# A decoder block on eight cores: masks, decay, identity and own rows made on chip, and three transfers issued from other places

## What was changed

- The identity, the same-token mask, the causal mask, the decay, the counting row and the ones-and-zeros matrices that pick the core's own tokens are made from two GpSimd counts and 20 columns per partition (`own_in`), which also hold c. `keep_in`, `c_cols` and the mask and decay columns of `tables` are no longer loaded; `tables` goes from 1,088 to 384 columns.
- The core's own rotary rows come from four matmuls on `tab`, and its own rows of x from eight matmuls on the last 32 columns of `h`; ScalarE copies both out of PSUM. `x_rows` is no longer loaded.
- SyncE issues `own_in` and then the stream. ScalarE issues x.
- `keys` lies in the memory of `h`, and ScalarE issues its load once the projection `gr` is made.

The diff, cut to its core (the places that only rename an operand are left out):

```diff
-KEEP = dict(ident=(0, P), same_token=(P, 2 * P), half=(2 * P, 2 * P + 2), quarter=(2 * P + 2, 2 * P + 6),
-            iota=(2 * P + 6, 2 * P + 6 + PTOP))
-KEEP_W = 2 * P + 6 + PTOP
-TAB = dict(causal=(0, 256), decay=(256, 512), att=(512, 640), ret=(640, 896), att_own=(896, 960), ret_own=(960, 1088))
-TAB_W = 1088
+OWN = dict(c=(0, 8), half=(8, 10), quarter=(10, 14), row=(14, 15), token_of=(15, 16), token=(16, 17), decay=(17, 18),
+           row_of_chunk=(18, 20))
+OWN_W = 20
+TAB = dict(att=(0, 128), ret=(128, 384))
+TAB_W = 384
+OWN_TAB = dict(att=(0, 64), ret=(64, 192))
 KIWI = ATT_D + ATT_H
...
-        keys = sb("keys", 2 * PEER_H, NKEYS)
-        keep = sb("keep", KEEP_W)
-        tab = sb("tab", TAB_W)
+        own = sb("own", OWN_W)
+        key_at, token_at = sb("key_at", T), sb("token_at", P)
+        ident, same_token = sb("ident", P), sb("same_token", P)
+        token_row = sb("token_row", TC, P)
+        causal, decay, distance = sb("causal", T), sb("decay", T), sb("distance", T)
+        tab, own_tab = sb("tab", TAB_W), sb("own_tab", 192)
         rows = sb("rows", DQ)
         kiwi = sb("kiwi", KC, KIWI)
...
+        keys = h[:].rearrange("p k t -> p (k t)")[:, 0:2 * PEER_H * NKEYS].rearrange("p (a n) -> p a n", n=NKEYS)
+
...
-            sp.dma_start(c_col[:], c_cols).then_inc(c_loaded, 16)
-            sp.dma_start(keep[:], keep_in).then_inc(keep_loaded, 16)
-            sp.dma_start(h[:], xT).then_inc(x_loaded, 16)
+            sp.dma_start(own[:], own_in).then_inc(own_loaded, 16)
             for n in range(N_UNITS):
                 if n >= RING:
 
                     sp.wait_ge(*used(n - RING))
                 if n == FIRST_UNIT["in", "qi"]:
                     sp.dma_start(tab[:], tables).then_inc(tab_loaded, 16)
-                if n == FIRST_UNIT["in", "va"]:
-                    sp.dma_start(x_own[:], x_rows).then_inc(x_own_loaded, 16)
-                if n == FIRST_UNIT["pq", 0]:
-                    sp.dma_start(keys[:], keys_in).then_inc(keys_loaded, 16)
                 sp.dma_start(unit(n)[:], stream[n]).then_inc(slot_loaded[n % RING], 16)
...
+            pool.iota(key_at[:], [[1, T]], base=0, channel_multiplier=0, allow_small_or_imprecise_dtypes=True
+                      ).then_inc(counted, 1)
+            pool.iota(token_at[:], [[0, G], [1, TO]], base=0, channel_multiplier=0, allow_small_or_imprecise_dtypes=True
+                      ).then_inc(counted, 1)
             pool.memset(rows[:], 0.0).then_inc(rows_cleared, 1)
...
-            e.wait_ge(c_loaded, 16)
-            e.activation(c_tmp[:], c_col[:], ACT.Exp, scale=-1.0).then_inc(c_exp, 1)
+            e.dma_start(h[:], xT).then_inc(x_loaded, 16)
+            e.wait_ge(own_loaded, 16)
+            e.activation(c_tmp[:], owned("c"), ACT.Exp, scale=-1.0).then_inc(c_exp, 1)
+            e.wait_ge(distance_ready, 1)
+            e.activation(decay[:], distance[:], ACT.Exp, scale=owned("decay")).then_inc(decay_exp, 1)
             e.wait_ge(c_spread, 1)
             copy(c_row[:], ps[:, C_ROW[0]:C_ROW[0] + 2, :].rearrange("p a n -> p (a n)"), c_row_copied)
             e.wait_ge(x_loaded, 16)
             for i in range(2):
                 half = slice(i * KC // 2, (i + 1) * KC // 2)
                 e.activation(squares[:, half, :], h[:, half, :], ACT.Square).then_inc(squared, 1)
+            e.wait_ge(x_own_ready, 1)
+            copy(x_own[:], ps[:, X_OWN, 0:DQ], x_own_copied)
...
+            e.wait_ge(own_tab_ready, 1)
+            copy(own_tab[:], ps[:, OWN_ROWS, 0:192], own_tab_copied)
...
             e.wait_ge(*made(("in", "gr")))
+            e.dma_start(keys, keys_in).then_inc(keys_loaded, 16)
...
             e.memset(mean_w[:], 1.0 / D).then_inc(means_ready, 1)
+            e.wait_ge(own_loaded, 16)
+            e.wait_ge(counted, 2)
+            e.tensor_scalar(ident[:], key_at[:, 0:P], owned("row"), None, ALU.is_equal).then_inc(ident_ready, 1)
+            e.tensor_scalar(distance[:], key_at[:], owned("token"), None, ALU.subtract).then_inc(distance_ready, 1)
+            link(e.tensor_scalar(same_token[:], token_at[:], owned("token_of"), None, ALU.is_equal))
             e.wait_ge(c_exp, 1)
             link(e.tensor_scalar(c_tmp[:], c_tmp[:], 1.0, None, ALU.add))
             link(e.reciprocal(c_tmp[:], c_tmp[:]))
-            e.tensor_tensor(c_col[:], c_col[:], c_tmp[:], ALU.mult).then_inc(c_ready, 1)
-            e.wait_ge(keep_loaded, 16)
+            e.tensor_tensor(c_col[:], owned("c"), c_tmp[:], ALU.mult).then_inc(c_ready, 1)
             for dq in range(G):
-                e.tensor_scalar(spread_w[:, dq, :], same_token, kept("quarter")[:, dq:dq + 1], None, ALU.mult)
+                e.tensor_scalar(spread_w[:, dq, :], same_token[:], owned("quarter")[:, dq:dq + 1], None, ALU.mult)
+            for c in range(TC):
+                last = e.tensor_scalar(token_row[:, c, :], token_at[:], owned("row_of_chunk")[:, c:c + 1], None, ALU.is_equal)
+            last.then_inc(token_rows_ready, 1)
+            e.tensor_scalar(causal[:], key_at[:], owned("token"), NEG, ALU.is_gt, ALU.mult)
+            e.wait_ge(distance_ready, 1)
+            e.wait_ge(decay_exp, 1)
+            e.scalar_tensor_tensor(out=decay[:], in0=distance[:], scalar=0.0, in1=decay[:], op0=ALU.is_le, op1=ALU.mult)
...
+            e.wait_ge(x_own_ready, 1)
             link(e.tensor_tensor(h[:], h[:], rstd[:, None, :].to_broadcast([P, KC, TE]), ALU.mult))
...
                 rotate(pairs(q_rot[w][:], n, 64 // n), pairs(ps[:, Q[w], 0:P], n, 64 // n),
-                       tb("ret_own" if w == "qr" else "att_own"), n, 64 // n, q_rotated[w])
+                       own_tb("ret" if w == "qr" else "att"), n, 64 // n, q_rotated[w])
...
+            e.wait_ge(own_tab_copied, 1)
             rotate_query("qi")
...
-            link(e.tensor_tensor(isc[:], ps[:, ISC, 0:T], tb("causal"), ALU.add))
+            link(e.tensor_tensor(isc[:], ps[:, ISC, 0:T], causal[:], ALU.add))
...
-            link(e.tensor_tensor(mask[:], mask[:], tb("causal"), ALU.add))
+            link(e.tensor_tensor(mask[:], mask[:], causal[:], ALU.add))
...
-            e.tensor_tensor(inner[:], ps[:, INNER, 0:T], tb("decay"), ALU.mult).then_inc(inner_decayed, 1)
+            e.scalar_tensor_tensor(out=inner[:], in0=ps[:, INNER, 0:T], scalar=float(RET_D) ** -0.5, in1=decay[:],
+                                   op0=ALU.mult, op1=ALU.mult).then_inc(inner_decayed, 1)
...
-            e.wait_ge(x_own_loaded, 16)
+            e.wait_ge(x_own_copied, 1)
...
-            e.wait_ge(keep_loaded, 16)
+            e.wait_ge(ident_ready, 1)
             e.wait_ge(c_ready, 1)
             spread_columns(c_col, P, lambda k: ps[:, C_ROW[k // 4], P * (k % 4):P * (k % 4) + P]).then_inc(c_spread, 1)
 
+            e.wait_ge(x_loaded, 16)
+            for k in range(KC):
+                last = e.matmul(ps[quarter(k // 2), X_OWN, P * (k % 2):P * (k % 2) + P], h[:, k, T:TE], ident[:], start=True, stop=True)
+            last.then_inc(x_own_ready, 1)
...
+            e.wait_ge(tab_loaded, 16)
+            e.wait_ge(token_rows_ready, 1)
+            e.wait_ge(c_row_copied, 1)
+            for name, (first, end) in OWN_TAB.items():
+                for c in range(TC):
+                    at = (end - first) * c
+                    last = e.matmul(ps[:, OWN_ROWS, first:end], token_row[:, c, :], tb(name)[:, at:at + end - first],
+                                    start=(c == 0), stop=(c == TC - 1))
+            last.then_inc(own_tab_ready, 1)
...
+    p = np.arange(P)
+    same = [p[:, None] // 64 == np.arange(2)[None, :], p[:, None] // TO == np.arange(G)[None, :], p[:, None], p[:, None] % TO]
     out = []
     for core in range(CORES):
-        mine = TO * core + np.arange(TO)
-        diff = mine[:, None] - np.arange(T)[None, :]
-        causal = np.tile(np.where(diff >= 0, 0.0, NEG), (G, 1))
-        decay = np.concatenate([np.where(diff >= 0, np.exp(g * np.maximum(diff, 0)), 0.0) * RET_D ** -0.5 for g in log_g])
-        out.append(np.concatenate([causal, decay, keys(cs_att), keys(cs_ret), np.tile(cs_att[mine], (G, 1)),
-                                   np.tile(cs_ret[mine], (G, 1))], axis=1).astype(np.float32))
-    p = np.arange(P)
-    keep = np.concatenate([np.eye(P), p[:, None] % TO == p[None, :] % TO, p[:, None] // 64 == np.arange(2)[None, :],
-                           p[:, None] // TO == np.arange(G)[None, :], np.tile(np.arange(PTOP), (P, 1))],
-                          axis=1).astype(np.float32)
-    return out, np.ascontiguousarray(keep)
+        first = TO * core
+        out.append(np.concatenate([*same, first + p[:, None] % TO, -log_g[p // TO, None],
+                                   p[:, None] + P * np.arange(TC)[None, :] - first], axis=1).astype(np.float32))
+    return out, np.concatenate([keys(cs_att), keys(cs_ret)], axis=1)
...
-        "c_cols": columns(c[0]),
-        "keep_in": keep,
+        "tables": tables,
...
-            "tables": own_tables[core],
```

(56 more changed lines are left out.)

## The computation

```python
mod = silu(c) @ w_ada + b_ada                      # 6 x 1024 modulation values
sh_m, sc_m, gt_m, sh_f, sc_f, gt_f = split(mod)
h = rmsnorm(x, norm_mix_g) * (1 + sc_m) + sh_m
qa, ka, va, qi, ki, wi, qr, kr, vr, gr = split(h @ w_in)
qa, ka, qi, ki = (rotate(v, rope) for v in (qa, ka, qi, ki))
# indexer: causal scores, 64 best keys of each query, then 8 heads x 64 of attention on them
iscore = where(s <= t, sum_h wi[t, h] * relu(qi[t, h] . ki[s] * 64 ** -0.5), -inf)
att = softmax_over(top_64(iscore), qa . ka * 64 ** -0.5) @ va
# retention, 4 heads x 128, decay of head h: g_h = 1 - 2 ** (-5 - h)
inner[t, s] = (rotate(qr)[t] . rotate(kr)[s]) * 128 ** -0.5 * (g_h ** (t - s) if s <= t else 0)
ret = silu(gr) * groupnorm(inner @ vr)
x = x + gt_m * (concat(att, ret) @ w_out)
h = rmsnorm(x, norm_ffn_g) * (1 + sc_f) + sh_f
# PEER: 8 heads, 2 x 128 sub-keys, 16 of 16,384 experts per head and token
qry = h @ w_pq
e, gate = top_16_products(qry . sub_keys)
x = x + gt_f * sum_e(gate_e * gelu(u_emb[e] . h) * v_emb[e])
return rmsnorm(x, norm_final_g)
```

## Baseline

| What | Value |
|---|---|
| time, median of 3 runs | 289.05 us (288.53 to 290.25) |
| profiled execution: its own time | 288.18 us |
| profiled execution: span of the slowest core (5) | 286.4 us |
| spans of the eight cores | 284.1 to 286.4 us |
| busy: TensorE, VectorE, ScalarE, GpSimd | 169.5, 135.6, 37.0, 42.1 us |
| moved by DMA | 91.84 MB, mean 321 GB/s |
| share of the chain of waits that is DMA | 66% |

### Profiler output for the unedited kernel

How to read it: one execution, slowest core, us unless ns; L and a number is a source line. 1 busy time by engine, 2 the same in 40 slices (tenths; PEclk the granted TensorE clock), 3 DMA queues, 4 the chain that set the end, 5 groups by cost and what they waited for, 6 DMA issues and landing times.

```text
span 286.4 us, 3492 instructions; the slowest of 8 cores (284.1 to 286.4 us)
## 1 busy us (share of the span) xinstructions
PE 169.5 (59%) x1399; PEld 80.9 (28%) x1399; DVE 135.6 (47%) x349; ACT 37.0 (13%) x91; POOL 42.1 (15%) x44
## 2 busy tenths in 40 slices
PE   3594489985999999947384552444233333333443
PEld 3361156434543464434151311211000000000000
DVE  2024023099944984725200580877445444544752
ACT  2610030000104010204020101321000000000020
POOL 3000000000000000000000074215535334700000
PEclk9999658998999999989877755758555555555555
DMA  7999999999999999999999999999999999999950
GB/s 154 321 341 330 346 342 331 344 347 330 346 336 339 323 347 318 349 334 350 336 341 342 316 343 332 334 351 332 330 347 339 340 335 342 311 350 332 307 222 19
DMA packets 13839, 91.84 MB, mean 321 GB/s; under 512 B 1696, under 2 KB 2096, under 8 KB 3328
## 3 DMA queue, kind: packets, MB, share of 16 engines
q1 hardware_dynamic: 8496, 57.72, 60.0%
q0 software_dynamic: 5328, 33.90, 35.1%
HBM read 91.49 MB, written 0.13 MB: 320 GB/s over the span
## 4 chain that ended last, share of the span: by engine, by line
DMA 66%; PE 13%; DVE 7%; issue 6%; SPq 5%; POOL 1%; POOLq 1%; ACT 0%; DVEq 0%
DMA ring<-stream 43%; DMA ring<-experts,eid 12%; DMA ring<-experts,half_id 11%; PE ps L767 7%; SPq L293 5%; DVE shared L693 2%; PE ps L757 1%; PE ps L980 1%; POOL ring L321 1%; POOLq L89 1%; PE ps L775 1%; PE ps L953 1%; PE ps L847 1%; PE ps L732 1%; PE ps L966 0%
## 5 line engine op out<-in xcount | busy, mean ns | idle before, releaser
L980 PE MATMUL ps<-ring,lhs 128*32 128x256 f32 x256 | 32.4, 593 | 54.3 <-DVE lhs L684 48.1
L312 POOL DMA_INDIRECT ring<-experts,eid x28 | 30.4, 1086 | 197.7 <-DVE eid L640 161.1
L693 DVE CUSTOM_DVE_ANT_0 shared<-ring,shared 128x1024 f32<-128x1024 f32 x32 | 39.2, 1225 | 38.0 <-DMA ring<-experts,eid 37.1
L767 PE MATMUL ps<-ring,h 128*128 128x512 f32 x128 | 56.3, 595 | 0.0
L767 PEld LDWEIGHTS ps<-ring,h 128*128 128x128 f32 x128 | 23.8, 190 | 28.4 <-issue 28.3
L489 DVE CUSTOM_DVE_ANT_0 ring<-ring,c_row 128x1024 f32<-128x1024 f32 x24 | 28.0, 1219 | 5.1 <-DMA ring<-stream 5.1
L980 PEld LDWEIGHTS ps<-ring,lhs 128*32 128x32 f32 x256 | 7.1, 135 | 79.6 <-issue 71.7
L732 PE MATMUL ps<-ring,c_col 128*32 128x256 f32 x192 | 16.9, 497 | 15.3 <-DMA ring<-stream 15.3
L328 ACT ACTIVATE shared<-ps 128x512 f32<-128x512 f32 (+1 forms) x16 | 7.7, 515 | 73.2 <-PE ps L775 26.1
L953 PE MATMUL ps<-ring,hfT 128*32 128x256 f32 x128 | 11.7, 505 | 8.1 <-DMA ring<-stream 8.1
L418 ACT ACTIVATE gelus<-dots 128x1 f32<-128x1 f32 x32 | 6.4, 202 | 75.0 <-DVE dots L693 72.3
(11 more groups left out here) (186 smaller groups left out, 161.7 us busy)
## 6 DMA issues: line engine op xcount, KB each, us to landing
ring<-stream SPq DMA_DIRECT2D x52, 1024.0 KB, 33.0
h<-xT SPq DMA_DIRECT2D x1, 1152.0 KB, 9.1
keys<-keys_in SPq DMA_DIRECT2D x1, 1024.0 KB, 33.4
tab<-tables SPq DMA_DIRECT2D x1, 544.0 KB, 29.6
ring<-experts,eid POOLq DMA_INDIRECT x28, 35.1
kiwi<-kiwi_in POOLq DMA_DIRECT2D x1, 288.0 KB, 10.7
keep<-keep_in SPq DMA_DIRECT2D x1, 139.0 KB, 3.5
x_own<-x_rows SPq DMA_DIRECT2D x1, 128.0 KB, 31.4
```

What stands on the lines that cost most here:

```text
L312: pool.indirect_dma_start(out=unit(n)[:], out_offset=None, in_=experts, in_offset=bass.IndirectOffsetOnAxis(ap=eid[:, j:j + 1], axis=0)).t ...
L693: e.tensor_tensor_reduce(u_prod, unit(n)[:, 0:D], h_spread, 1.0, 0.0, ALU.mult, ALU.add, dots[:, j:j + 1]).then_inc(dot_ready, 1)
L767: last = e.matmul(ps[:, banks[c], :], h[:, k, P * c:P * c + P], block_w, start=(k == 0), stop=(k == KC - 1))
L980: last = e.matmul(ps[quarter(dq), EXPERTS, 0:DQ], lhs[j % LHS_RING][:], unit(n)[:, first:first + DQ], start=(j == 0), stop=(j == N_GATHERS ...
```

## Timing with the edit

The edit saved 0.65% of the run time.

| | before | changed |
|---|---|---|
| median of 8 runs | 289.33 us (288.53 to 290.64) | 287.32 us (286.6 to 287.98) |
| ratio, with its 95% interval | | 0.9935 (0.9913 to 0.9956) |
| the same pair on a second chip (6 runs of the changed kernel, 29 of before) | 292.69 us | 289.85 us, ratio 0.9903 (0.9872 to 0.9934) |
| spans of the eight cores, profiled execution | 284.1 to 286.4 us | 282.5 to 284.4 us |
| profiled execution: its own time, span of the slowest core | 288.18, 286.4 us | 286.62, 284.4 us |

The kernel is faster by 2.0 us on the first chip and by 2.8 us on the second, where 2.6 us had been forecast.

What follows compares the result with a forecast made beforehand. The prediction took the stream of bytes through the DMA engines to bound the kernel. 1.9 us for bytes and 0.7 us for the start, with nothing for work on chip, gave -2.6 us: 286.5 us, range 285.0 to 288.8.

Steps and rivals of the forecast that it cites:

- 613 KB less: Whole kernel: tables shrink, keep and own rows of x go, own columns are added; 0.628 MB at 337 GB/s saves 1.9 us.
- The start: Head of the stream: one transfer ahead instead of three, x beside it, so the queues fill about 0.7 us sooner.
- the sum of 2.6 us: Whole kernel: the saving from bytes no longer moved plus the earlier filling of the queues, -2.6 us.
- Work made on chip: First 45 us: some twelve VectorE operations, two GpSimd counts, twelve small matmuls while TensorE mostly waits; nothing added to the end.
- x "may land later": Start: x shares the DMA engines with the stream and may land later, within TensorE's slack in the first 45 us.
- The rival: Keys issued near 128 us land about 161.8, 3.3 us after first use; DMA runs dry, 290 us; no chance of its own.

## Review

### Why the prediction was right, and where it was loose

**The main cause: fewer bytes through DMA engines that are busy nearly all the time.** The prediction said that DMA bounds the kernel, and that 613 KB less are worth their time at the middle rate, 1.9 us. That bytes are the cause was shown by putting them back. With 613 KB of zeros loaded again, and all else as changed, the kernel took 292.41 us against 289.85 of the changed one and 292.69 of before: 2.56 of the 2.84 us of gain on that chip are the bytes. With them loaded threefold it took 296.04 us on another chip, where before took 292.77. The 1.255 MB between these two cost 3.73 us of mean span (standard error 0.25 us), which is 336 GB/s, and from 60 to 260 us the cores of both moved 334 to 336; by the medians it was 3.55 us, or 354 GB/s. The first 0.63 MB came out dearer than the 1.88 us that the rate gives: 2.41 us of mean span, with standard errors of 0.24 and 0.15 us for the two means, and 2.56 us in the medians. This half microsecond may be chance, or it may have to do with where the bytes stand, early in the stream; no run parts the two.

**The start: 0.7 us were forecast, and its size is not settled.** The step said that one transfer instead of three ahead of the stream, with x beside it, fills the queues 0.7 us sooner. The order of issue alone, on the old kernel, gave 1.0 us in the medians but 0.35 us in the mean span; x put back on SyncE in the changed kernel cost 0.83 and 0.65 us, with a standard error of 0.33 us for the latter. Yet with the removed bytes loaded again the changed kernel, which has the new start too, was only 0.28 us faster than before in the medians and 0.26 us in the mean span. So the sum of 2.6 us lies near the 2.0 and 2.8 us measured in part by luck: on the second chip it was about 2.6 us of bytes and 0.3 us of all the rest, and not 1.9 and 0.7.

The road of the start was another than the step had as well. The issue moved from 2.12 to 1.18 us, and from 2 to 4 us the slowest core moved 188 instead of 113 GB/s; but from 4 to 8 us it moved less than before (218 and 255 GB/s, where it had been 239 and 323). Part of that comparison is between two kinds of core. In every execution profiled, one core of each neighbouring pair moved more in the first 16 us (the leading core) than the other (the trailing core), and the core with the longest span was a leading one before (247 GB/s) and a trailing one afterwards (245). Role for role the changed kernel's first 16 us were fuller by 13 to 16 GB/s; one profile of the slowest core alone would have shown a start that gives nothing.

The Trainium skill says in "DMA: Bandwidth & Descriptors", section "Issuing engines are not separate DMA queues", that all issuing engines share the same 16 DMA engines, and that issuing from several saves only the time to issue. The traces agree on the rate, 334 to 336 GB/s from 60 to 260 us in every kernel run on the second chip, whichever engine issued x. With x from ScalarE the stream's first issue came at 1.18 instead of 1.66 us, and those 0.48 us are of the size of the 0.65 us of mean span that this order was worth.

**Work made on chip: nothing was put for it, and no run parts it from the rest.** The diff has seven new operations of VectorE, not some twelve. With all of the new work in place and the old bytes moved, the mean span was that of the kernel which had only the order of issue changed (288.82 against 288.73 us), so it costs a few tenths in the span at most, if both kernels' starts are worth the same. The time was 0.73 us longer than that kernel's in the medians (292.41 against 291.68 us), though the two intervals overlap; about 0.4 us of this lies outside the longest span. VectorE starts the new work late, at 6.59 us on the slowest core, but TensorE's first matmuls on the stream began at 19.07 us, where they had begun at 19.70; over the eight cores it was 16.4 to 19.2 us against 15.5 to 19.8.

**The step that missed: x "may land later".** x landed sooner. It was issued at 0.75 us and took 7.2 to 9.0 us on the eight cores, where it had been issued at 1.65 us and took 7.2 to 9.3. What came late were the 10 KB of own columns in the other queue: 3.1 to 5.8 us after their issue, where c's 4 KB had taken 1.6 to 2.0. On the slowest core that delay was made up before TensorE's first matmuls on the stream, at 19.07 us.

**The rival did not come.** The danger named was that the keys, issued only after the gate's projection, land after their first use, which would make 290 us. (Its sum is slightly off: 128 and 33.4 us make 161.4, not 161.8, which changes nothing.) They were issued at 126.99 us, near the estimated 128, but landed after 12.0 us instead of the old 33.4, and lay there 17 us before their use. The prediction's reason, that their queue is empty, fits, as ScalarE issued nothing but x, 126 us earlier; it was not tested by itself.

**What the sum left out.** The time contains more than the longest span. This rest was 1.87 us in the kernel before, 1.79 us with only the order changed, and 2.18 to 2.23 us in every kernel that makes the masks on chip. About 0.33 us of the gain in the spans is given back there. GpSimd's two counts, added alone to the kernel before, brought only 0.08 us of it; the cause of the rest stays open. On the second chip the account is: mean span 2.67 us shorter, slowest core's span 3.0 us shorter (290.8 to 287.8 in the mean of the runs), time 2.8 us shorter in the medians.

### What to carry to other kernels

Where the DMA engines are busy in nearly every window and the middle windows show one rate, that rate is a fair price of a byte, and even 0.7% of the bytes shows in the time; small constants that engines with slack can compute need not be loaded. Test it by putting the bytes back as zeros that nothing reads, once and then several times, which parts them from all that came with them. Then ask whether what is left fits the other terms: here the total was near the forecast while its parts were not. Look at the start on every core and not on the slowest alone, compare leading cores with leading ones, and look at the time itself beside the spans.

### What the runs showed of the hardware that was not expected

A small transfer at the head of one queue is slow when a large one starts beside it on another. The own columns, 128 rows of 80 bytes, landed 1.6 to 2.3 us after their issue when x followed in the same queue, and 3.1 to 5.9 us after it when x was issued at the same moment from ScalarE, over the eight cores of one execution of the first and two of the second. In the kernel before with only the order of issue changed it shows too: c's 4 KB landed after 2.2 to 2.9 us, where they had taken 1.6 to 2.0 us in the kernel before, with keep and x behind them in the same queue. The Trainium skill states in "DMA: Bandwidth & Descriptors", section "Queues, rings and completion order", that each DMA engine takes turns between the queues that have work, a packet at a time; the traces agree with that in direction, and no run here shows the single turns or explains the size of the delay. As the stream stands behind the own columns in their queue, x had the DMA engines more to itself meanwhile: with c and keep's transfers in place of the own columns, and x behind keep on ScalarE, x took 11.6 to 13.9 us to land, against 7.2 to 9.0. That last link is read from these traces and was not tested by itself.

In all eight profiled executions, on three chips, exactly one core of each pair 0 and 1, 2 and 3, 4 and 5, 6 and 7 was among the four that moved most in the first 16 us. Which one it is changes: it was cores 1, 3, 4 and 6 in one execution of the changed kernel (262 to 267 GB/s against 244 to 251), cores 1, 2, 4 and 7 in the other (253 to 260 against 232 to 244), and on the same chip as the latter cores 0, 3, 4 and 6 in the kernel with the bytes put back (255 to 260 against 236 to 245). Why a pair divides so was not tested; from 60 to 260 us both cores of a pair move the same within 1 GB/s.
